# Products of constants on TensorE in three places of a two-layer decoder step

## The diff under test

A helper `idle_products(bank, n)` issues n products of two constants, the identity (128 columns of weights) and `decay` (512 columns), into a bank that nobody reads afterwards. It is called with bank 7 in three places: 3 products at the top of each layer; 2 products in the tiles 1 to 3 of the second branch, between the transposes of the last tile's output and the wait for `wl`, once bank 7 is free; and at the first expert rows 2 products once `rows_ready` is given (all rows are in their slots) and 1 behind the first rows' transposes. Nothing else differs.

```diff
+            def idle_products(bank, n):
+
+                for _ in range(n):
+                    W.matmul(bk[bank], C("ident"), C("decay"), start=True, stop=True)
+
             with pe.Fori(0, DEPTH) as L:
 
+                idle_products(7, 3)
                 for t in range(NT):
                     for h in range(2):
                         turn(2 + h, ("hT", t, h), [hn[0:rows(t), t % 2, (4 * h + i) * P:(4 * h + i + 1) * P] for i in range(4)],
...
                         for h in range(2):
                             turn(2 + h, ("yT", t - 1, h), [yb[0:rows(t - 1), (4 * h + i) * P:(4 * h + i + 1) * P] for i in range(4)], ("y", t - 1))
 
+                    if 0 < t < SAMPLE:
+                        banks[7].wait_freed(pe, ("bx", t - 1))
+                        idle_products(7, 2)
                     banks[4].wait_freed(pe, ("cb", t))
...
                 def multiply_tiles(first, count):
                     last = first + count - 1
+                    if first == 0:
+                        signal("rows_ready").wait(pe, "all")
+                        idle_products(7, 2)
                     turn_rows(0, first, first // 2)
+                    if first == 0:
+                        idle_products(7, 1)
                     gate_up_mm(0, first)
```

## What the kernel has to compute

```
for i in range(2):                               # layers
    proj = rmsnorm(x) @ w_in                     # q, k, v, gates, x/B/C, z, dt
    ret_y = retention(q, k, v, state_ret) ...    # first branch, chunks of 128 tokens
    ssd_y = ssd(conv(xbc), dt, B, C, state) ...  # second branch, chunks of 128 tokens:
    #   w    = exp(segment sums) * (C B^T) * dt
    #   y    = w @ x + exp(cum) * (C @ state)
    #   state = exp(cum_end) * state + (B, x) products
    x = x + (sigmoid(g_ret) * ret_y + sigmoid(g_ssd) * ssd_y) @ w_o
    x = x + moe(rmsnorm(x))                      # 16 experts, each token goes to 2 of them
return rmsnorm(x), new states
```

## Baseline

| what | value |
|---|---|
| time, median of 3 runs | 2397.95 us (2389.79 to 2399.14) |
| the profiled execution, its own time | 2386.74 us |
| its span in the profile | 2384.9 us |
| TensorE (PE) busy | 2140.3 us, 90% |
| PE's share of the chain that ended last | 86% |
| VectorE (DVE), ScalarE (ACT), GpSimd (POOL) busy | 613.2, 387.1, 191.4 us |
| mean granted TensorE clock | 0.933 |

### One profiled run, no edit

How to read it: one execution, slowest core, us unless ns; L and a number is a source line. 1 busy time by engine, 2 the same in 40 slices (tenths; PEclk the granted TensorE clock), 3 DMA queues, 4 the chain that set the end, 5 groups by cost and what they waited for, 6 DMA issues and landing times.

```text
span 2384.9 us, 20374 instructions
## 1 busy us (share of the span) xinstructions
PE 2140.3 (90%) x7874; PEld 1278.5 (54%) x7874; DVE 613.2 (26%) x1325; ACT 387.1 (16%) x853; POOL 191.4 (8%) x208
## 2 busy tenths in 40 slices
PE   6999999999995799999299999989999949999981
PEld 5656655577753344444176575546777424444440
DVE  3355444400114000000244553343011230000003
ACT  2222333200001001110112233340000000110111
POOL 0420131100000000000200101220000010000001
PEclk9999998799998899999699999898999979999995
DMA  6842201112112689997350212010221146999964
GB/s 251 253 154 108 73 1 49 45 53 106 71 71 108 234 337 335 334 335 279 134 228 36 96 68 73 1 58 36 76 117 53 55 162 246 334 335 336 335 255 141
DMA packets 44583, 379.77 MB, mean 159 GB/s; under 512 B 4838, under 2 KB 5094, under 8 KB 26316
## 3 DMA queue, kind: packets, MB, share of 16 engines
q1 hardware_dynamic: 30028, 326.13, 36.7%
q0 software_dynamic: 9856, 35.66, 4.8%
q10 hardware_dynamic: 4608, 16.78, 1.7%
HBM read 319.29 MB, written 59.26 MB: 159 GB/s over the span
## 4 chain that ended last, share of the span: by engine, by line
PE 86%; DVE 3%; issue 3%; DMA 3%; POOL 2%; ACT 2%; POOLq 0%; SPq 0%; DVEq 0%; ACTq 0%
PE psum L573 30%; PE psum L935 19%; PE psum L584 14%; PE psum L946 9%; PE psum L763 2%; PE psum L563 2%; PE psum L923 1%; PE psum L809 1%; PE psum L595 1%; PE psum L749 1%; ACT arena L1126 1%; POOL slot_in L1759 1%; DMA ring<-in_w_down 1%; PE psum L775 1%; DMA arena<-slot_out,slot_i 1%
## 5 line engine op out<-in xcount | busy, mean ns | idle before, releaser
L573 PE MATMUL psum<-arena,ring 128*128 128x288 f32 x2944 | 722.6, 409 | 0.0
L573 PEld LDWEIGHTS psum<-arena,ring 128*128 128x128 f32 x2944 | 561.9, 191 | 158.7 <-issue 3.0
L935 PE MATMUL psum<-ring,arena 128*128 128x512 f32 x1024 | 447.9, 596 | 2.8 <-DVE arena L1649 2.8
L584 PE MATMUL psum<-ring,arena 128*128 128x512 f32 x768 | 338.1, 596 | 2.6 <-DVE arena L1530 2.6
L935 PEld LDWEIGHTS psum<-ring,arena 128*128 128x128 f32 x1024 | 193.2, 191 | 234.9 <-issue 231.4
L946 PE MATMUL psum<-ring,arena 128*128 128x512 f32 x512 | 231.3, 606 | 16.8 <-DMA ring<-in_w_down 16.8
L584 PEld LDWEIGHTS psum<-ring,arena 128*128 128x128 f32 x768 | 144.6, 191 | 183.8 <-issue 183.8
L1642 DVE TENSOR_TENSOR arena<-arena,psum 128x512 f32<-128x512 f32 x32 | 22.0, 687 | 591.0 <-ACT arena L1190 591.0
L946 PEld LDWEIGHTS psum<-ring,arena 128*128 128x128 f32 x512 | 97.2, 195 | 129.2 <-issue 129.2
L563 PE MATMUL psum<-const,arena 128*128 128x128 f32 (+4 forms) x512 | 70.4, 281 | 75.3 <-DVE arena L1283 57.4
L563 PEld LDWEIGHTS psum<-const,arena 128*128 128x128 f32 (+4 forms) x512 | 56.9, 144 | 103.5 <-DVE arena L1283 58.2
(11 more groups left out here) (251 smaller groups left out, 1500.0 us busy)
## 6 DMA issues: line engine op xcount, KB each, us to landing
ring<-in_w_dense SPq DMA_DIRECT2D x32, 2048.0 KB, 8.1
ring<-in_w_gate SPq DMA_DIRECT2D x32, 2048.0 KB, 8.5
ring<-in_w_up SPq DMA_DIRECT2D x32, 2048.0 KB, 7.7
ring<-in_w_down SPq DMA_DIRECT2D x32, 2048.0 KB, 8.7
arena<-slot_in SPq DMA_DIRECT2D x32, 512.0 KB, 8.4
slot_out<-arena ACTq DMA_DIRECT2D x32, 512.0 KB, 8.1
slot_in<-zero POOLq DMA_DIRECT2D x24, 512.0 KB, 11.7
out<-arena SPq DMA_DIRECT2D x5, 2048.0 KB, 6.2
```

The source lines that it names most:

```text
L573: last = W.matmul(b.ap[:, 0:HALF], w[:, k, cc * P:cc * P + P], rhs[:, k, half * HALF:(half + 1) * HALF], start=(k == 0), stop=(k == lhs_k ...
L584: last = W.matmul(b.ap[0:rows(t), :], src[:, k, tok(t)], win(name)[:, k, :], start=(k == 0), stop=(k == KD - 1))
L935: last = W.matmul(bk[which], xsT[:, s, k, :], w[:, k, :], start=(k == 0), stop=(k == KD - 1))
```

## Expected

TensorE was taken to set the pace, with 86% of the chain that ended last. Savings of 14 us (tiles), 2 (expert rows) and 1 (layers' tops) sum to 17 us, giving 2381 us, range 2368 to 2394 us.

## Timing with the edit

The edit saved 1.2% of the run time.

| | before | after |
|---|---|---|
| median | 2393.87 us (2385.27 to 2399.14) | 2365.00 us (2357.62 to 2370.53) |
| ratio to before | | 0.9877 (95% interval 0.9856 to 0.9898) |
| the profiled execution, its own time | 2386.74 us | 2362.19 us |
| its span | 2384.9 us | 2360.3 us |
| mean granted TensorE clock | 0.933 | 0.944 |

The kernel became 1.2% faster, 28.9 us by the medians and 24.6 us between the two traces. The median of before is now that of four runs.

A forecast was written before the change was run, and what follows sets the result against it.

The forecast's parts named there:

- TensorE sets the pace in these tiles: Second branch's tiles: TensorE carries 86% of the chain that ended last, so what slows it is paid in full.
- A fall of the clock costs 3.2 us in a tile, and 4.0 in tile 2: Second branch, weights' products to next projection: a clock fall costs 3.2 us, and about 4.0 us in tile 2.
- If no tile fell: Second branch, tiles 1 to 3 of both layers: 2 x (3.2 + 4.0 + 3.2) = 21 us would go.
- The two products fill about half of the gap: Gap ahead of the weights' products, 1.78 us: two products fill about half of it and delay nothing.
- Two thirds of the falls go, 14 us: Second branch's tiles: two thirds of the clock falls were expected to go, saving 14 us.
- The first expert rows return 1 us in each layer: First expert rows: an earlier rise of the clock returns about 1 us in each layer, 2 us in the sum.
- A layer's top returns 0.5 us: Top of each layer: at most 0.7 us to be had, 0.5 counted, 1 us in the sum.
- The way to the other side: Second branch's tiles: clock falls as before, products at the lower clock overrun their gaps by some tenths of a microsecond: 2400 us.

## Afterwards

### Why the prediction had the direction right and the size too small

The main cause: in three tiles of the second branch of each layer (tiles 1 to 3) TensorE stood still for 1.77 us, waiting for the weights `wl`, and then multiplied by them in thin work (32 products of 64 columns). Soon after it had resumed, the granted clock fell to the lower of its two levels, 1.2 in place of 2.4 GHz, for most of the 9 to 10 us up to the next projection: in tile 1 of the first layer it was 0.51 over 7.0 of the 9.05 us. Two products of constants take 1.72 us at the full clock, nearly as long as the gap, and with them in it the clock fell in none of the six tiles. In the traces this is 11.3 us in each layer, 22.6 of 24.6 us. With these products alone the kernel took 2366.36 us against 2395.47 before, a ratio of 0.9881, where the whole change has 0.9877. With products of 16 columns in the same place, which leave 1.42 us of the gap open, it took 2392.44 us, and all six tiles fell. What the thin work adds to the gap isn't shown, as no run changed it.

The prediction said 2381 us, with a range down to 2368; measured was 2365.0. Step by step:

- *TensorE sets the pace in these tiles, so a slow tile is paid in full.* Right: each tile's saving stands in the start of the next one, 28.4 us between the weights' products where it was 31.6 and 33.2.
- *A fall of the clock costs 3.2 us in a tile, and 4.0 in tile 2.* Right for tiles 1 and 3 (3.2 each). Tile 2 gave 4.85 us: the lower clock reached into the projection behind it, 7.64 us in place of 7.06, and the estimate looked at the weights' products alone. "If no tile fell" was put at 21 us and came to 22.6.
- *The two products fill about half of the gap.* This is the step that failed. Half is what comes out if one product is taken for one MATMUL record of 0.43 us; the prediction gives no working for it. In float32 each product has two such records: the projection's 16 records per tile are 8 products of 512 columns in 6.87 us, 0.86 us for one. The rows for it were there before the change. So the two take 1.72 us and fill the gap; one alone left 0.91 of 1.77 us.
- *Two thirds of the falls go, 14 us.* It followed from the half gap, and from tile 0, the branch's first, which had kept its clock behind a longer gap of 1.96 us and no product. That tile was an exception: over both layers of six traces tile 0 kept its clock once in twelve (3.79 us for the weights' products) and lost it eleven times (4.58 to 6.91 us), in the second layer of the same trace too. Two thirds is what one product does, which does fill half: with one per tile 4 of 6 tiles kept the clock, and the kernel took 2373.78 us. With two, 6 of 6 kept it. This term of the sum was short by 22.6 - 14 = 8.6 us.
- *The first expert rows return 1 us in each layer.* Roughly right: 1.2 and 1.6 us in the traces, as the first gate and up products took 14.00 us in place of 15.38 and 15.58.
- *A layer's top returns 0.5 us.* Wrong: the prediction put the products' own time there at nothing. Three of them, begun at the lower clock, took 4.26 us in the first layer and 4.97 in the second, and the transposes had to wait for them. Their eight first transposes then ran at the full clock, 1.04 us in place of 1.98, but that gave back less than the wait. Counted from VectorE's first instruction on the data of the layer to the first projection, the first layer's top took 13.10 us with the products against 12.57 before, and the second's 9.70 against 9.56. With the same products and none in the tiles it was 13.89 and 11.19 us. That the first layer's projection started 1.45 us earlier in the trace after is luck: the constants were there 1.98 us earlier.
- *The way to the other side, that the clock falls in the tiles as before and the products run over their gaps, 2400 us.* In the tiles neither happened; it was at the layers' tops that the products held up the work behind them.

The two traces differ by 24.6 us, and the medians by 28.9. The other 4.3 us are the choice of runs: the profiled execution of before lay 7.1 us under its median, that of after 2.8 us under its own. Where falls lie in tiles without products differs between runs; tile 0 of the first layer kept its clock in the profile before and lost it in the one after, at 4.8 us. The estimate priced one lucky trace and subtracted from the median of the three runs known then, 2397.95 us; with the fourth run that median is 2393.87, so 4.1 us of the distance from 2381 to 2365.0 are the starting point and not the saving.

The Trainium skill, page "TensorE: Matmul & The Clock Gate", section "A second HAM failure mode: psum-queue depth-cycling", tells of a kernel that cycles through its PSUM banks and in which TensorE's short idle times between groups of matmuls are frequent enough to make the clock swing between its levels. The traces here agree, with a wait for the weights in place of the banks: behind gaps of 1.77 us the clock fell in all six tiles before and was back at 1.00 from 336.0 us on in tile 1.

### What to carry to other kernels

Before a stretch that TensorE bounds, look at each short gap together with the work behind it: a gap of 1.8 us ahead of thin products cost 3.2 to 4.9 us in each of six tiles here, more than the gap itself. If the gap can't be closed by real work, try products of constants that take as long as the gap, measured at the clock at which they will run and counted in records per product; here they removed the loss. Put none where the engine may still be at its lower clock and the next work is near: the same products take twice as long there (4.97 us for three, where 0.86 us each would be 2.6) and stand in its way. Before a stretch at a program's or a layer's start is compared between two traces, look when its data came: a difference of 2 us there hid the cost of the products.

### What the runs showed of the hardware

In one trace the same gap and the same work went both ways. With one product of constants per tile and 0.91 us of gap left, the weights' products took 3.76 us in tile 1 and 4.72 us in tile 3. So whether a tile falls hangs on something besides its gap and its work, the runs don't show on what, and one tile, or one trace, proves little. The clock also fell late: in tile 1 of before TensorE worked again from 327.2 us, and the rate changed at about 329.1 us (0.57 from 329.0 to 329.5 us is a fall in the first tenth of a microsecond). Stretches from the trace of before (length, busy of PE, PEld, DVE, ACT and POOL, granted clock, DMA share, GB/s):

```profile
326.50:327.00 0.50, 0.00 (x0) 0.00 (x0) 0.50 (x2) 0.50 (x1) 0.00 (x0) 1.00 0.00 0
...
328.50:329.00 0.50, 0.50 (x7) 0.50 (x6) 0.00 (x0) 0.50 (x1) 0.00 (x0) 1.00 0.00 0
329.00:329.50 0.50, 0.50 (x5) 0.50 (x4) 0.00 (x0) 0.45 (x1) 0.00 (x0) 0.57 0.00 0
...
335.50:336.00 0.50, 0.50 (x4) 0.00 (x0) 0.50 (x2) 0.00 (x0) 0.00 (x0) 0.60 0.00 0
336.00:336.50 0.50, 0.50 (x3) 0.30 (x2) 0.50 (x1) 0.00 (x0) 0.00 (x0) 1.00 0.00 0
```

```profile
327.20:329.00 1.80, 1.78 (x16) 1.80 (x17) 0.47 (x1) 1.78 (x3) 0.00 (x0) 1.00 0.00 0
329.00:336.00 7.00, 7.00 (x26) 4.20 (x25) 1.30 (x3) 0.45 (x1) 0.00 (x0) 0.51 0.01 2
```

Whoever looks only at the stretch of the gap sees a clock of 1.00 there; the loss stands in the work behind it.

Transposes raised the clock as well. At the second layer's top of before TensorE did nothing but the transposes of L563 from 1195.4 us on, and the clock rose in the middle of them:

```profile
1195.00:1195.50 0.50, 0.09 (x1) 0.09 (x2) 0.50 (x2) 0.00 (x0) 0.00 (x0) 0.50 1.06 393
...
1199.00:1199.50 0.50, 0.36 (x3) 0.08 (x2) 0.50 (x2) 0.00 (x0) 0.00 (x0) 0.53 0.65 269
1199.50:1200.00 0.50, 0.50 (x4) 0.34 (x4) 0.50 (x2) 0.00 (x0) 0.00 (x0) 1.00 1.02 425
```

The Trainium skill, page "TensorE: Matmul & The Clock Gate", section "Part 4: PE-mode transpose", says that the full rate doesn't engage for transposes in transpose mode; its times are for bf16. For the float32 transposes of this kernel, issued by `W.transpose`, the trace differs: 0.50 became 1.00 at 1199.5 us with no other work on TensorE.
